# An mLSTM scan whose turns are reordered between the engines of one core

## What was changed

The scan is written anew; the parts before and after it stay, save that the output buffer is no longer cleared. The staging copies of gate columns and queries are gone, and every engine reads the columns of the tile. The row broadcast, the exponential's argument and the exponential of a turn are issued at the end of the turn two before it, with two banks and two buffers for them. ScalarE scales the state products and writes the outputs, one instruction a head. Outputs are added on GpSimd only where a tile has had one already. The context's new states have their own buffer, and the given states are loaded when the scan starts. Removed lines that stand in full in the kernel above are left out of the diff.

```diff
@@ -1975,7 +1975,6 @@
                     for t in range(NT):
                         pool.wait_ge(q_loaded[t % 2], 32 * (t // 2 + 1))
                         pool.tensor_scalar(kk[:, t], kk[:, t], W ** -0.5, None, ALU.mult).then_inc(k_scaled, 1)
-                    pool.memset(hs[:], 0.0)
                 @block.tensor
                 def _(pe):
@@ -2026,194 +2025,214 @@
...
         with ExitStack() as s2:
...
+            CC = self.sb(s2, "ml_context_state", [P, 2, H, AUG])
             kw = self.sb(s2, "ml_k_weighted", [P, 2, H * W])
             arg = self.sb(s2, "ml_arg", [P, 2, H * P])
             wt = self.sb(s2, "ml_weights", [P, 2, H * P])
             pt = self.sb(s2, "ml_weighted", [P, 2, H * P])
-            inter = self.sb(s2, "ml_inter", [P, H, AUG])
-            num = self.sb(s2, "ml_num", [P, H, AUG])
+            inter = self.sb(s2, "ml_inter", [P, 2, H, AUG])
+            num = self.sb(s2, "ml_num", [P, 2, H, AUG])
             hn = self.sb(s2, "ml_h_turn", [P, 2, H, W])
-            den = self.sb(s2, "ml_den", [P, 3, H])
-            rb = self.ps(s2, "ml_r_bank", [P, 512])
+            den = self.sb(s2, "ml_den", [P, 2, 3, H])
+            rb = self.ps(s2, "ml_r_bank", [P, 2, 512])
             ab = self.ps(s2, "ml_num_banks", [P, 2, 2, 256])
             bb = self.ps(s2, "ml_inter_banks", [P, 2, 2, 256])
             ub = self.ps(s2, "ml_update_banks", [P, 2, 2, 256])
             halves = lambda x: x.rearrange("p (a b) e -> p a b e", a=2)
...
+            TURNS = 2 * NT
+            class Turn:
+                def __init__(self, n):
+                    step = n // 2
+                    self.n, self.d, self.first = n, n % 2, step == 0
+                    self.tile = 0 if step == 0 else (step if self.d == 0 else NT - step)
+                    self.adds = n == 1 or step > NT // 2
+                    self.added = sum(1 for i in range(n) if i == 1 or i // 2 > NT // 2)
+            turns = [Turn(n) for n in range(TURNS)]
             with nc.Block() as block:
                 @block.sync
                 def _(sync):
...
+                    sync.dma_start(CT[:], self.t["state"]).then_inc(state_in, 16)
                     sync.wait_ge(state_done, 2)
-                    sync.dma_start(self.t["new_state"], CT[:]).then_inc(state_out, 16)
+                    sync.dma_start(self.t["new_state"], CC[:]).then_inc(state_out, 16)
                     sync.wait_ge(state_out, 16)
-                    sync.dma_start(CT[:], self.t["state"]).then_inc(state_in, 16)
                 @block.gpsimd
                 def _(pool):
...
+                    def weight_keys(x):
+                        if not x.first:
+                            pool.wait_ge(upd_done, x.n - 1)
+                        pool.tensor_tensor(kw[:, x.d].rearrange("p (h w) -> p h w", h=H), kk[:, x.tile].rearrange("p (h w) -> p h w", h=H),
+                                           self.gate_cols[:, x.tile, WS, x.d, :, None].broadcast_to([P, H, W]), ALU.mult).then_inc(kw_done, 1)
+                    def decay(x):
+                        pool.wait_ge(inter_done, x.n - 1)
+                        pool.tensor_tensor(CT[:, x.d], CT[:, x.d], self.gate_cols[:, x.tile, DEC, x.d, :, None].broadcast_to([P, H, AUG]),
+                                           ALU.mult).then_inc(decayed, 1)
+                    def add_output(x):
+                        pool.wait_ge(h_done, x.n + 1)
+                        pool.tensor_tensor(hs[:, x.tile], hs[:, x.tile], hn[:, x.d], ALU.add).then_inc(h_added, 1)
+                    weight_keys(turns[0])
+                    weight_keys(turns[1])
+                    for x in turns:
+                        if not x.first:
+                            decay(x)
+                        if x.n > 0 and turns[x.n - 1].adds:
+                            add_output(turns[x.n - 1])
+                        if x.n + 2 < TURNS:
+                            weight_keys(turns[x.n + 2])
+                    add_output(turns[TURNS - 1])
                 @block.tensor
                 def _(pe):
...
+                    def broadcast_rows(x):
+                        if not x.first:
+                            pe.wait_ge(arg_done, x.n - 1)
                         for h in range(H):
...
+                            mm = nc.tensor.transpose(rb[:, x.d, h * P:(h + 1) * P],
+                                                     self.gate_cols[:, x.tile, RR, x.d, h:h + 1].to_broadcast([P, P]), self.ident)
                         mm.then_inc(r_turned, 1)
...
+                    broadcast_rows(turns[0])
+                    broadcast_rows(turns[1])
+                    for x in turns:
+                        n, d = x.n, x.d
+                        v = lambda h: vv[:, x.tile, h, :]
+                        if not x.first:
                             pe.wait_ge(state_in, 16)
...
+                            if n >= 4:
+                                pe.wait_ge(state_done, n - 1)
+                                pe.wait_ge(inter_scaled, n - 2)
+                            elif n == 3:
+                                pe.wait_ge(inter_scaled, 1)
                             for h in range(H):
...
+                                mm = nc.tensor.matmul(bb[:, h // 2, h % 2, 0:AUG], qT[:, x.tile, h * P:(h + 1) * P], CT[:, d, h], start=True, stop=True)
                             mm.then_inc(inter_done, 1)
...
                         pe.wait_ge(pt_done, n + 1)
+                        if n > 0:
+                            pe.wait_ge(summed, n)
                         for h in range(H):
                             mm = nc.tensor.matmul(ab[:, h // 2, h % 2, 0:AUG], pt[:, d, h * P:(h + 1) * P], v(h), start=True, stop=True)
                         mm.then_inc(num_done, 1)
...
+                        pe.wait_ge(kw_done, n + 1)
+                        if n > 0:
                             pe.wait_ge(state_done, n)
                         for h in range(H):
                             mm = nc.tensor.matmul(ub[:, h // 2, h % 2, 0:AUG], kw[:, d, h * P:(h + 1) * P], v(h), start=True, stop=True)
                         mm.then_inc(upd_done, 1)
...
+                        if n + 2 < TURNS:
+                            broadcast_rows(turns[n + 2])
                 @block.scalar
                 def _(act):
...
+                    def weights(x):
+                        act.wait_ge(arg_done, x.n + 1)
+                        if not x.first:
+                            act.wait_ge(pt_done, x.n - 1)
                         for h in range(H):
                             cols = slice(h * P, (h + 1) * P)
...
+                            op = nc.scalar.activation(wt[:, x.d, cols], arg[:, x.d, cols], ACT.Exp, bias=self.gate_cols[:, x.tile, A, x.d, h:h + 1])
+                        op.then_inc(w_done, 1)
+                    def scale_inter(x):
+                        act.wait_ge(inter_done, x.n - 1)
+                        if x.n >= 4:
+                            act.wait_ge(summed, x.n - 1)
+                        for h in range(H):
+                            op = nc.scalar.activation(inter[:, x.d, h], bb[:, h // 2, h % 2, 0:AUG], ACT.Copy,
+                                                      scale=self.gate_cols[:, x.tile, WI, x.d, h:h + 1])
+                        op.then_inc(inter_scaled, 1)
+                    def output(x):
+                        act.wait_ge(den_done, x.n + 1)
+                        if x.adds and x.added:
+                            act.wait_ge(h_added, x.added)
+                        for h in range(H):
+                            out = hn[:, x.d, h] if x.adds else hs[:, x.tile, h]
+                            op = nc.scalar.activation(out, num[:, x.d, h, 0:W], ACT.Copy, scale=den[:, x.d, 2, h:h + 1])
+                        op.then_inc(h_done, 1)
+                    weights(turns[0])
+                    weights(turns[1])
+                    for x in turns:
+                        if not x.first:
+                            scale_inter(x)
+                        if x.n > 0:
+                            output(turns[x.n - 1])
+                        if x.n + 2 < TURNS:
+                            weights(turns[x.n + 2])
+                    output(turns[TURNS - 1])
                 @block.vector
                 def _(dve):
...
+                    link = Link(dve, own)
+                    def weight_arg(x):
+                        mask = self.par("mask_fwd" if x.d == 0 else "mask_bwd")
+                        dve.wait_ge(r_turned, x.n + 1)
+                        if not x.first:
+                            dve.wait_ge(w_done, x.n - 1)
+                        nc.vector.scalar_tensor_tensor(out=arg[:, x.d].rearrange("p (h t) -> p h t", h=H), in0=rb[:, x.d].rearrange("p (h t) -> p h t", h=H),
                                                        scalar=-1.0, in1=mask[:, None, :].broadcast_to([P, H, P]),
```

(105 more changed lines are left out.)

4 lines of the change are left out of this document (removed).

## What the kernel has to compute

```python
def step(carry, xs):
    C, n, m = carry
    qt, kt, vt, it, lf = xs
    ...
    w_intra = jnp.exp(dmat - m_t[:, :, None, :])
    w_inter = jnp.exp(inter - m_t)
    qk = jnp.einsum('bthd,bshd->btsh', qt, kt) * w_intra
    num = jnp.einsum('btsh,bshe->bthe', qk, vt) + w_inter[..., None] * jnp.einsum('bhed,bthd->bthe', C, qt)
    den = jnp.sum(qk, axis=2) + w_inter * jnp.einsum('bhd,bthd->bth', n, qt)
    hout = num / jnp.maximum(jnp.abs(den), jnp.exp(-m_t))[..., None]
    m_new = m_t[:, -1]
    w_s = jnp.exp(bcum[:, -1:, :] - bcum + it - m_new[:, None, :])
    decay = jnp.exp(bcum[:, -1] + m - m_new)
    C_new = decay[..., None, None] * C + jnp.einsum('bsh,bshe,bshd->bhed', w_s, vt, kt)
    n_new = decay[..., None] * n + jnp.einsum('bsh,bshd->bhd', w_s, kt)
    return (C_new, n_new, m_new), hout
...
h = h_f + rev(h_b)
```

## Where the time went without the edit

| what | value |
|---|---|
| time, median of 3 runs (lowest to highest) | 3887.41 us (3885.12 to 3890.84) |
| the profiled execution, its own time | 3892.87 us |
| its span; mean granted TensorE clock | 3891.1 us; 0.939 |
| busy over the span: PE, DVE, ACT, POOL | 3370.2, 2036.8, 1111.2, 1825.4 us |
| clearing of the output buffer (POOL, ahead of the scan) | 578.65 to 582.59 us; the last score copy (DVE) ends at 583.66 |
| the scan: first staging copy starts, last output add ends | 583.96 and 720.54 us |
| store of the new states issued; load of the given ones issued | 599.34 us; 602.01 us |
| per turn on POOL: staging copies, key weighting, decay, output add | 0.20 and 0.62, 1.04, 1.05, 1.27 us |
| per turn on DVE: state products scaled, output product | 0.68, 0.69 us |
| per turn on DVE: three steps of the denominator | 0.17, 0.16, 0.18 us |
| eight TensorE instructions of one product, two turns in a row | 1.06 us at 643.78; 1.93 us at 651.69 |
| granted TensorE clock, 641.5 to 656 and 656 to 670.5 us | 0.76, 0.88 |
| function table loads of ACT in the whole span | 1.28 us each; none in the scan |

### Profiler output for the unedited kernel

How to read it: one execution, slowest core, us unless ns; L and a number is a source line. 1 busy time by engine, 2 the same in 40 slices (tenths; PEclk the granted TensorE clock), 3 DMA queues, 4 the chain that set the end, 5 groups by cost and what they waited for, 6 DMA issues and landing times. The chain is left out here.

```text
span 3891.1 us, 51407 instructions
## 1 busy us (share of the span) xinstructions
PE 3370.2 (87%) x17312; PEld 2930.7 (75%) x17312; DVE 2036.8 (52%) x3664; ACT 1111.2 (29%) x2499; POOL 1825.4 (47%) x1704
## 2 busy tenths in 40 slices
PE   5989876467777999999996877888879799999999
PEld 3777735356666999999995665777768699999998
DVE  3789846677734233333334677888872333333333
ACT  4111121356622111011012116888860401101100
POOL 0631114445530544554552546888850255446445
PEclk9999987679988999999998887999999899999999
DMA  5168740210020111011001212000011111110111
GB/s 189 55 243 297 273 139 12 84 28 15 11 92 11 55 55 43 32 54 42 34 33 49 90 66 50 17 16 16 13 47 46 60 38 43 49 38 32 54 43 49
DMA packets 137945, 254.02 MB, mean 65 GB/s; under 512 B 65400, under 2 KB 81048, under 8 KB 133824
## 3 DMA queue, kind: packets, MB, share of 16 engines
q1 hardware_dynamic: 137744, 252.39, 19.0%
q10 hardware_dynamic: 80, 0.08, 0.0%
HBM read 208.30 MB, written 44.91 MB: 65 GB/s over the span
## 5 line engine op out<-in xcount | busy, mean ns | idle before, releaser
L836 POOL TENSOR_TENSOR x<-x,ff_gated 128x512 f32<-128x512 f32 x396 | 513.2, 1297 | 319.0 <-DVE ff_gated L921 296.7
L830 POOL TENSOR_TENSOR ff_lo<-ff_raw,ff_hi 128x1024 fp32r<-128x1024 f32 x132 | 329.0, 2500 | 547.1 <-ACT ff_hi L797 547.1
L921 DVE TENSOR_TENSOR ff_gated<-ff_y_banks,gate_tokens 128x512 f32<-128x512 f32 x396 | 274.0, 692 | 412.4 <-PE ff_y_banks L895 412.4
L630 PE MATMUL tile_sum<-w_hi,tokens_hi 128*128 128x512 f32 x1008 | 404.8, 402 | 76.8 <-DVE w_lo L661 45.3
L797 ACT ACTIVATE ff_hi<-ff_raw 128x1024 fp32r<-128x1024 f32 x132 | 137.9, 1060 | 1118.7 <-PE ff_y_banks L895 720.5
L910 DVE TENSOR_TENSOR ff_silu<-ff_silu,ff_up_banks 128x384 f32<-128x384 f32 x132 | 72.6, 550 | 718.2 <-PE ff_up_banks L866 718.2
L631 PE MATMUL tile_sum<-w_lo,tokens_hi 128*128 128x512 f32 x1008 | 401.9, 399 | 0.0
L632 PE MATMUL tile_sum<-w_hi,tokens_lo 128*128 128x512 f32 x1008 | 401.0, 398 | 0.0
L862 PE MATMUL ff_gate_banks<-tokens_hi,ff_hi 128*128 128x384 f32 x1056 | 354.5, 336 | 19.4 <-POOL ff_lo L830 19.4
L863 PE MATMUL ff_gate_banks<-tokens_lo,ff_hi 128*128 128x384 f32 x1056 | 354.0, 335 | 0.0
L863 PE MATMUL ff_up_banks<-tokens_lo,ff_hi 128*128 128x384 f32 x1056 | 353.2, 334 | 0.0
(11 more groups left out here) (257 smaller groups left out, 7472.2 us busy)
## 6 DMA issues: line engine op xcount, KB each, us to landing
ff_raw<-in_w_ffn SPq DMA_DIRECT2D x132, 512.0 KB, 3.2
mod_unit<-in_w_mod SPq DMA_DIRECT2D x80, 512.0 KB, 5.6
scratch_mixer_in<-tile_out SPq DMA_DIRECT2D x90, 256.0 KB, 3.2
w_raw<-in_w_in_even SPq DMA_DIRECT2D x14, 1024.0 KB, 8.8
scratch_mod_acc<-qk_work SPq DMA_DIRECT2D x20, 512.0 KB, 6.6
mod_acc_back<-scratch_mod_acc SPq DMA_DIRECT2D x20, 512.0 KB, 4.8
q_double<-scratch_mixer_in SPq DMA_DIRECT2D x72, 128.0 KB, 2.5
mod_raw<-in_w_mod SPq DMA_DIRECT2D x8, 1024.0 KB, 6.4
```

The lines of the kernel that those rows point to most:

```text
L630: nc.tensor.matmul(acc, self.hi[k // 4][:, k % 4, mine], w_hi, start=(k == 0), stop=False)
L830: pool.tensor_tensor(lo[:, u], raw[:, slot], hi[:, u].bitcast(F32), ALU.subtract).then_inc(lo_done, 1)
L836: pool.tensor_tensor(self.x[:, t, cols], self.x[:, t, cols], y[:, m % YB], ALU.add).then_inc(added, 1)
```

## Measured

New time over old: 0.9893, so faster.

The changed kernel takes 3846.45 us in the median (3840.34 to 3848.42, 4 runs) beside 3886.26 us before (4 runs): a ratio of 0.9893, with a 95% interval of 0.9881 to 0.9905, or 39.8 us less. The profiled execution took 3847.66 us.

What follows compares the result with a forecast made beforehand. VectorE with its two waits was taken to set the scan's pace. From the first total near 589.5 us, 17 turns of 5.6 us and a 4 us tail end near 689: 32 us less, 3855.5 us, range 3846 to 3867.

Steps and rivals of the forecast that it cites:

- Where it acts: In the mLSTM scan, 136.6 us long with block boundaries on both sides; its gain should reach the end in full.
- What set the pace before: In the scan's turns of 7.27 us, VectorE with about 5 us of work and two waits sets the pace.
- the row wait: VectorE's wait for the row broadcast, 22.0 us in all, hanging on GpSimd's staging copy; claimed to go.
- The wait for the exponentials stays: VectorE's wait of 24.2 us in all stays: four activations, 1.28 us, stand between a turn's argument and its weighted scores.
- The turn of 5.6 us: New scan cycle: argument 0.69, exponentials 1.34, scaling 1.3, total 0.70, denominator 0.6, state update 0.69, hand-overs 0.3.
- hand-overs: A term of 0.3 us in the new cycle of a scan turn.
- TensorE's clock: TensorE's work in a turn: about 3.8 us at high clock, 6.4 at low; a little counted for that.
- The given state: It no longer waits for the new state's store: 8.30 us of TensorE idle, some 6 us of lost time.
- The strongest way to slower, function tables: ScalarE loading tables at each exponential/copy change, 1.28 us twice a turn: turn 8.1 us, kernel about 3900; slower 0.02.

## Afterwards

### Why the prediction was right in direction and too small in size

The main cause of the measured 39.8 us: the time from one mLSTM turn to the next fell from 7.27 to 4.96 us, because two things went that set VectorE's circle. The first was a chain of GpSimd: two staging copies, key weighting, decay and output add, 4.0 us in a row from the output product on. Its last link, the add, held VectorE's weighted scores: they could not end before it had. The second was VectorE's own extra work, the scaling and the output product.

Shown by runs: the kernel before with a nearly empty output add took 3878.6 us beside 3888.0. With the staging copies removed and the rows made two turns ahead, alone, it took 3874.8, 13.2 less; its turns took 5.91 us where GpSimd held nothing. The changed kernel with the two products back on VectorE took 3870.3 beside 3846.45, so ScalarE's help is the largest part, 23.8 us once the rest is in. There too a turn without a hold took 5.91 us. So 1.36 us of a turn's gain are the circle through GpSimd and 0.95 VectorE's own work. The 23.8 us are more than that work, because VectorE's output product, once back, was held itself: 1.58 us in place of 0.69 in 10 of 14 turns. The separate state buffer is worth 5.5 us more. The parts need not add up, since each moves what GpSimd and VectorE do at the same time; ScalarE's help on the kernel before, alone, was not tried.

**Where it acts: right.** The prediction put the gain in the scan and said that it would reach the end in full. The scan became 42.7 us shorter in the trace, the kernel 39.8 in the medians.

**What set the pace before: wrong.** The prediction took VectorE's two waits, for the row broadcast and for the exponentials, for the pace. With the output add made small the row wait stayed as long (21.5 us in all, from 22.0), and yet the turn fell from 7.27 to 6.76 us. The pace was the hold: the scores ended 0.54 to 0.56 us behind GpSimd's add in all 14 latent turns in which both ran together, and their 1101 ns in the mean, beside 692 ns for other instructions of that size, gave it away. The list of waits doesn't have it, since a held instruction counts as busy. This error didn't enter the predicted sum, which adds up the new circle and takes no difference from the old one. The sum has no term for holds either. That this went well was luck: in 14 of 18 turns of the changed kernel the scores were held again, for 0.3 us or more, but ScalarE's scaling, which the sum waits for as well, took as long. The Trainium skill, "GPSIMD Engine Reference", section "Key points", says that GpSimd shares its SBUF interfaces with VectorE and contends with VectorE instructions that have two SBUF inputs. The traces agree: scores, output product and denominator steps stretch, while the sum and the state update, with one input from PSUM, stay at 0.69 us beside a busy GpSimd. An exception is told at the end.

**The wait for the exponentials stays: right.** It is 22.8 us in the changed kernel. The run that moved the argument ahead of the denominator took it to 1.4 us and the kernel to 3832.4, so this wait was part of the turn's chain.

**The turn of 5.6 us: the mis-sized term.** The prediction added up VectorE's circle in the changed kernel to 5.6 us. The chain of steps was right, and it closes as forecast, but it takes 4.96 us. The steps, as predicted and as measured: argument and exponentials 2.03 and 2.03; scaling beside the scores 1.3 and 1.12; total 0.70 and 0.73; denominator 0.6 and 0.49, since the update doesn't wait for the last of its three steps; state update 0.69 and 0.59, since an instruction of VectorE that waits for nothing started 0.09 us ahead of the end of the one before (639.24 and 639.33); hand-overs 0.3 and nothing, because the 1.34 us wait already held them. Of the 0.66 us too much, 0.3 was this double count, and 0.18 the scaling. Over 17 turns 0.66 us make 11 us. Against the trace's 42.7 us, the 32 predicted lack 10.7. By the medians 3846.45 us lies at the lower edge of the range, 3846 to 3867, and the gain 8 us over the forecast one.

**TensorE's clock: the allowance was not needed.** The prediction counted a little for turns at the low level. The granted clock in the middle of the scan was 0.76 to 0.88 before, where TensorE paused for up to 3.4 us at a time. It is 1.00, the high level (2.4 GHz), from 600 to 650 us in the changed kernel, where its pauses are 1.4 us. With the two products back on VectorE the clock was 0.83, and VectorE's own work and the holds still account for every latent turn within 0.02 us.

**The given state: right.** Some 6 us were predicted. With one buffer again the changed kernel took 5.5 us more, and its scan 6.7.

**The strongest way to slower, function tables: didn't come.** No table load lies in the changed scan; ScalarE goes from exponential to copy and back once in each turn. The Trainium skill, "ScalarE: Activation LUTs", section "Table sets: the hidden batching unit", says that cheap functions such as copy are in every set; the trace agrees.

### What to carry to other kernels

An instruction's mean time is a witness: where it is longer than for others of its size on the same engine, look for what runs beside it, because a hold by another engine is in no list of waits. In a chain of several engines, read the period off start to start of successive instructions and don't add hand-overs to waits that contain them. After taking work from an engine, look at its order: moving one instruction ahead of three small ones gave 14.1 us here with no work changed.

### What the runs showed of the hardware

A VectorE instruction with two SBUF inputs that started while GpSimd was at its key weighting, decay or output add ended no earlier than a fixed time behind the end of GpSimd's: 0.01 to 0.03 us for 128x4 elements (668.76 and 668.74, 669.76 and 669.74 with the scaling back on VectorE), 0.54 to 0.56 us for 128x512 (647.01 and 647.56, 654.28 and 654.83 for the scores of before, 641.73 and 642.27 for an output product on VectorE in the changed kernel). Size is no protection: a 0.16 us step took 0.96.

GpSimd's instructions kept their length in these places (1.04 to 1.05 and 1.27 us). The other way round, when VectorE had started first, VectorE kept its length and GpSimd's instruction took longer, as here in the kernel of before with the rows made ahead (timeline):

```profile
607.26 0.69 DVE L2194 TENSOR_TENSOR ml_h_turn<-ml_num,ml_den 128x512 f32<-128x512 f32 x1
607.36 1.50 POOL L2082 TENSOR_TENSOR ml_state<-ml_state,gate_cols 128x516 f32<-128x516 f32 x1 [0.36 <-PE ml_inter_banks L2123]
```

Not every meeting of the two costs time. Behind the scan GpSimd takes a power of 128x4 elements in 1.02 us (683.90 in the changed kernel); a product of VectorE with two SBUF inputs of 128x512 that started inside it (684.05) took its plain 0.69 us. Why this one was not held stays open. Clearing of the output buffer, also removed, ended 1.07 us before the last score copy, which the scan waits for; no run removed it alone.
